# Small matrix products of a two-layer mixer kernel spread over row and column parts of TensorE

## The diff under test

The state updates and the products with the state before are issued in an order in which neighbours use other row halves and column halves of TensorE's array. The products inside a chunk are cut to the two diagonal 64 x 64 blocks. MLA's rotary products take 64 rows (before: 128 rows, with a key copy whose other half was set to zero by GpSimd), two heads on the two row halves; the zeroing and its wait go, and ScalarE copies the key once. NSA's products with the probabilities take 256 moving columns where they took two times 128. The decay sums (2 moving columns) and the scores against compressed keys (16 moving columns) are each cut into four products with 32 output rows, on the four column quarters.

```diff
@@ -275,7 +275,7 @@
         QnT, KnT = zt("QnT", 24576, [P, 8, SEQ]), zt("KnT", 32768, [P, 8, SEQ])
         Vm, zc = zt("Vm", 40960, [P, NT, 1024]), zt("zc", 40960, [P, NT, 1104])
         qr, QrT = zt("qr", 49792, [P, NT, 512]), zt("QrT", 53888, [P, 4, SEQ])
-        KrZ = zt("KrZ", 49792, [P, 2, SEQ])
+        KrT = zt("KrT", 49792, [P, SEQ])
         loga, kinv, E1 = zt("loga", 24576, [P, NT, 512]), zt("kinv", 28672, [P, NT, 512]), zt("E1", 32768, [P, NT, 512])
         qdT, kiT = zt("qdT", 36864, [P, 4, SEQ]), zt("kiT", 40960, [P, 4, SEQ])
         SS, oT = zt("SS", 45056, [P, 4, 3, P]), zt("oT", 51200, [P, 512])
@@ -496,8 +496,6 @@
                 dst = rsd[:, NORMS.index(name), :] if name in NORMS else pwo[:, 0:w]
                 pool.tensor_tensor(dst, pwi[:, 0:w], mhalf[:, 0:w], ALU.pow).then_inc(pw_done, 1)
                 if name == "cqkv":
-                    pool.wait_ge(qrt_ps, 1)
-                    pool.memset(KrZ[:, :, :], 0.0).then_inc(kz_ok, 1)
                     pool.wait_ge(gu_ps, 1)
                     pool.wait_ge(ge_v, 1)
                     pool.memset(AT[0][:, :, :], 0.0)
@@ -620,13 +618,14 @@
                     for b in range(2):
                         hd = 2 * t + b
                         for m in range(NT):
-                            o = MB[:, b, m * P:m * P + (m + 1) * P]
-                            mm(o, QnT[:, hd, m * P:(m + 1) * P], KnT[:, hd, 0:(m + 1) * P],
-                               start=True, stop=False)
-
-
-                            last = mm(o, QrT[:, t, m * P:(m + 1) * P], KrZ[:, b, 0:(m + 1) * P],
-                                      start=False, stop=True)
+                            mm(MB[:, b, m * P:m * P + (m + 1) * P], QnT[:, hd, m * P:(m + 1) * P],
+                               KnT[:, hd, 0:(m + 1) * P], start=(m == 0), stop=False, skip_group_check=True)
+
+                    for m in range(NT):
+                        for b in range(2):
+                            r = slice(64 * b, 64 * b + 64)
+                            last = mm(MB[:, b, m * P:m * P + (m + 1) * P], QrT[r, t, m * P:(m + 1) * P],
+                                      KrT[r, 0:(m + 1) * P], start=False, stop=True, skip_group_check=True)
                     last.then_inc(s_done, 1)
 
 
@@ -639,14 +638,12 @@
                     g, j = (t - 2) // 4, (t - 2) % 4
                     pe.wait_ge(pt_sb, MLA_STEPS + t - 1)
                     pe.wait_ge(pct_sb, g + 1)
-                    for m in range(NT):
-                        o = MB[:, 2, m * P:(m + 1) * P]
-                        mm(o, VB[:, g, j, :], PcT[:, g % 2, m * P:(m + 1) * P], start=True, stop=False)
-                        for b, v in enumerate((vs, vw)):
-                            for kt in range(m + 1):
-                                p0 = (m + kt) * P
-                                last = mm(o, v[:, kt, g * P:(g + 1) * P], PT1[:, b, p0:p0 + P],
-                                          start=False, stop=(b == 1 and kt == m))
+                    mm(MB[:, 2, 0:SEQ], VB[:, g, j, :], PcT[:, g % 2, :], start=True, stop=False)
+                    for b, v in enumerate((vs, vw)):
+                        mm(MB[:, 2, 0:SEQ], v[:, 0, g * P:(g + 1) * P], PT1[:, b, 0:SEQ], start=False, stop=False)
+                    for b, v in enumerate((vs, vw)):
+                        last = mm(MB[:, 2, P:SEQ], v[:, 1, g * P:(g + 1) * P], PT1[:, b, SEQ:3 * P],
+                                  start=False, stop=b == 1)
                     last.then_inc(pv_done, 1)
                 if t in CP_STEP:
                     pe.wait_ge(cs_ok, CP_STEP[t] + 1)
@@ -707,31 +704,35 @@
                     four_heads(lambda b: MB[:, 2 + b, :], lambda c, m: kinv[:, m, c * P:(c + 1) * P]).then_inc(gt_ps, 1)
                 if k == 3:
                     pe.wait_ge(gt_sb, 1)
-                    for c in (0, 2, 1):
-                        r = slice(64 * (c % 2), 64 * (c % 2) + 64)
-                        if c == 1:
+                    for half in range(2):
+                        if half:
                             pstep(last)
-                        for hd in range(8):
-                            pr, rr = pair_of(hd)
-                            last = mm(MB[rr, pr, c * P:(c + 1) * P], kg[r, c // 2, hd * 64:(hd + 1) * 64],
-                               vg[r, c // 2, hd * P:(hd + 1) * P], start=True, stop=True)
+                        for c, p0 in ((0, 0), (1, 2), (0, 1), (1, 3), (2, 0), (2, 1)):
+                            r = slice(64 * (c % 2), 64 * (c % 2) + 64)
+                            p0 = (p0 + 2 * half) % 4
+                            for hd in (2 * p0, 2 * p0 + 1):
+                                pr, rr = pair_of(hd)
+                                last = mm(MB[rr, pr, c * P:(c + 1) * P], kg[r, c // 2, hd * 64:(hd + 1) * 64],
+                                          vg[r, c // 2, hd * P:(hd + 1) * P], start=True, stop=True)
                     for pr in range(4):
                         for m in range(NT):
                             o = 384 + 4 * pr + 2 * m
-                            last = mm(MB[:, 0, o:o + 2], loga[:, m, pr * P:(pr + 1) * P], endm[:, 0:P:64],
-                                      start=True, stop=True)
+                            for r in range(0, P, 32):
+                                last = mm(MB[r:r + 32, 0, o:o + 2], loga[:, m, pr * P + r:pr * P + r + 32],
+                                          endm[:, 0:P:64], start=True, stop=True)
                     last.then_inc(gu_ps, 1)
                 if k == 4:
                     pe.wait_ge(gs_ok, 1)
-                    for odd in range(2):
-                        if odd:
+                    for k in range(8):
+                        if k == 4:
                             pstep(last)
-                        for m in range(NT):
-                            for hd in range(odd, 8, 2):
-                                pr, rr = pair_of(hd)
-                                last = mm(MB[:, 2 * m + hd // 4, (hd % 4) * P:(hd % 4 + 1) * P],
-                                          kiT[rr, pr, m * P:(m + 1) * P], qdT[rr, pr, m * P:(m + 1) * P],
-                                          start=True, stop=True)
+                        for odd in range(2):
+                            m, hd = (k // 4 + odd) % 2, 2 * (k % 4) + odd
+                            pr, rr = pair_of(hd)
+                            for o in (0, 64):
+                                c = slice(m * P + o, m * P + o + 64)
+                                last = mm(MB[o:o + 64, 2 * m + hd // 4, (hd % 4) * P + o:(hd % 4) * P + o + 64],
+                                          kiT[rr, pr, c], qdT[rr, pr, c], start=True, stop=True)
                     last.then_inc(at_ps, 1)
                 if k == 5:
                     pe.wait_ge(at_ok, 1)
@@ -741,17 +742,18 @@
                             e = hd % 4
                             mm(MB[:, 2 * m + hd // 4, e * P:(e + 1) * P], AT[m][:, hd // 4, e * P:(e + 1) * P],
                                vg[:, m, hd * P:(hd + 1) * P], start=(e == 0), stop=False, skip_group_check=True)
-                    for odd in range(2):
-                        if odd:
+                    for k in range(8):
+                        if k == 4:
                             pstep(last)
-                        for hd in range(odd, 8, 2):
+                        x = 2 * (k % 4)
+                        turn = [(1, x), (2, x + 1), (3, x + 1)] if k < 4 else [(1, x + 1), (2, x), (3, x)]
+                        for c, hd in turn:
                             pr, rr = pair_of(hd)
                             e = hd % 4
-                            for c in range(1, 4):
-                                q = slice(64 * (c % 2), 64 * (c % 2) + 64)
-                                last = mm(MB[q, 2 * (c // 2) + hd // 4, e * P:(e + 1) * P],
-                                          qdT[rr, pr, c * 64:(c + 1) * 64], SS[rr, pr, c - 1, :],
-                                          start=False, stop=True, skip_group_check=True)
+                            q = slice(64 * (c % 2), 64 * (c % 2) + 64)
+                            last = mm(MB[q, 2 * (c // 2) + hd // 4, e * P:(e + 1) * P],
+                                      qdT[rr, pr, c * 64:(c + 1) * 64], SS[rr, pr, c - 1, :],
+                                      start=False, stop=True, skip_group_check=True)
                     last.then_inc(go_ps, 1)
 
             def nsa_op(op, g):
@@ -766,8 +768,9 @@
                     for m in range(NT):
                         for j in range(4):
                             o = m * 64 + j * 16
-                            last = mm(PG[:, ob, 0, o:o + 16], QT[:, g % 2, j, m * P:(m + 1) * P],
-                                      KcT[:, g, 0:16], start=True, stop=True)
+                            for r in range(0, P, 32):
+                                last = mm(PG[r:r + 32, ob, 0, o:o + 16], QT[:, g % 2, j, m * P + r:m * P + r + 32],
```

(7 more changed lines are left out.)

## The program it belongs to

```python
# GLA
b = cumsum(log_a, chunk); b_end = b[..., -1:, :]
q_dec, k_inv, k_end = qf * exp(b), kf * exp(-b), kf * exp(b_end - b)
attn = where(causal, einsum('bhnid,bhnjd->bhnij', q_dec, k_inv), 0)   # 64 x 64 in a chunk
upd = einsum('bhnjd,bhnjv->bhndv', k_end, vf)
decay = exp(b_end)
s_prev = scan(s -> decay * s + upd)
o = attn @ v + einsum('bhnid,bhndv->bhniv', q_dec, s_prev)
# MLA
s = (q_nope @ k_nope^T + q_rope @ k_rope^T) * scale        # causal softmax, then P @ v
# NSA
s_cmp = q @ k_cmp^T                                        # 256 x 16 for each head
o = g0 * P_cmp @ v_cmp + g1 * P_sel @ v_sel + g2 * P_win @ v_win
```

## Baseline

| what | before |
|---|---|
| time, median of 3 (lowest to highest) | 2452.49 us (2452.15 to 2452.54) |
| profiled execution, its time / its span | 2452.12 / 2450.4 us |
| TensorE products (PE), busy | 2420.3 us (99%) |
| VectorE / ScalarE / GpSimd busy | 1458.2 (60%) / 1048.0 (43%) / 21.0 us (1%) |
| TensorE on the chain that ended last | 97% |
| of it the large products, line 542 | 88% in one memory, 1% in the other |
| granted clock of TensorE | 0.998 |

### Its profile

One profiled execution on the slowest core, in us unless ns is written; L12 is line 12 of the kernel. 1 busy time (PEld: TensorE's weight loads), 2 busy tenths in 40 slices (PEclk: granted clock), 3 DMA queues, 4 the chain that ended last, 5 costly groups with the idle time before them and its releaser, 6 DMA issues.

```text
span 2450.4 us, 29070 instructions
## 1 busy us (share of the span) xinstructions
PE 2420.3 (99%) x11512; PEld 2029.5 (83%) x11512; DVE 1458.2 (60%) x1476; ACT 1048.0 (43%) x1004; POOL 21.0 (1%) x39
## 2 busy tenths in 40 slices
PE   7999999999999999999999999999999999999999
PEld 7887888888888888888888888888888888888887
DVE  4654656664466545656676586566654566446575
ACT  5444345343344433445444355464343443334453
POOL 0000100000000000000000000000000000000000
PEclk9999999999999999999999999999999999999999
DMA  7554456665556555556555633456655665565464
GB/s 225 182 173 125 141 188 208 190 196 192 194 189 193 192 197 190 178 179 224 181 184 184 216 104 104 159 190 198 196 189 189 193 199 188 191 190 194 169 219 137
DMA packets 226960, 448.94 MB, mean 183 GB/s; under 512 B 7961, under 2 KB 19233, under 8 KB 225586
## 3 DMA queue, kind: packets, MB, share of 16 engines
q1 hardware_dynamic: 225218, 440.72, 55.1%
q10 hardware_dynamic: 1648, 6.89, 0.8%
HBM read 445.48 MB, written 2.10 MB: 183 GB/s over the span
## 4 chain that ended last, share of the span: by engine, by line
PE 97%; DVE 2%; ACT 1%; issue 0%; DMA 0%; ACTq 0%; DVEq 0%
PE PG L542 88%; PE MB L542 1%; PE MB L868 1%; PE MB L648 1%; PE MB L666 1%; PE MB L676 0%; ACT whl L1046 0%; PE MB L526 0%; DVE whl L1466 0%; PE MB L644 0%; PE PG L769 0%; PE MB L685 0%; PE PG L586 0%; PE PG L587 0%; PE PG L588 0%
## 5 line engine op out<-in xcount | busy, mean ns | idle before, releaser
L1466 DVE TENSOR_TENSOR whl<-raw,whl 128x2048 fp32r<-128x2048 f32 (+4 forms) x435 | 955.8, 2198 | 811.5 <-ACT whl L1046 811.4
L1046 ACT ACTIVATE whl<-raw 128x2048 fp32r<-128x2048 f32 (+4 forms) x435 | 800.9, 1841 | 1167.3 <-PE PG L542 1151.5
L542 PE MATMUL PG<-whl,XBh 128*128 128x512 f32 (+1 forms) x3376 | 797.3, 386 | 1.7 <-ACT XBh L1054 0.8
L542 PE MATMUL PG<-whl,XAh 128*128 128x512 f32 (+1 forms) x3136 | 745.6, 388 | 3.1 <-ACT whl L1046 2.2
L542 PEld LDWEIGHTS PG<-whl,XBh 128*128 128x128 f32 x3376 | 624.7, 188 | 128.2 <-issue 1.7
L542 PEld LDWEIGHTS PG<-whl,XAh 128*128 128x128 f32 x3136 | 586.4, 189 | 119.4 <-ACT whl L1046 2.6
L542 PE MATMUL PG<-whl,XBl 128*128 128x512 f32 (+1 forms) x1688 | 412.5, 386 | 0.0
L542 PE MATMUL PG<-whl,XAl 128*128 128x512 f32 (+1 forms) x1568 | 383.5, 386 | 0.0
L542 PEld LDWEIGHTS PG<-whl,XBl 128*128 128x128 f32 x1688 | 313.1, 188 | 63.1
L542 PEld LDWEIGHTS PG<-whl,XAl 128*128 128x128 f32 x1568 | 292.1, 188 | 57.2
L2030 DVE STREAM_TRANSPOSE HT<-Hb 32x256 f32<-32x256 f32 x256 | 111.5, 436 | 4.1
(11 more groups left out here) (337 smaller groups left out, 1065.3 us busy)
## 6 DMA issues: line engine op xcount, KB each, us to landing
raw<-in_ffn_w_gate SPq DMA_DIRECT2D x88, 1024.0 KB, 5.2
raw<-in_ffn_w_up SPq DMA_DIRECT2D x88, 1024.0 KB, 5.2
raw<-in_ffn_w_down SPq DMA_DIRECT2D x64, 1024.0 KB, 5.1
raw<-in_nsa_w_in SPq DMA_DIRECT2D x36, 1024.0 KB, 5.0
raw<-in_ple_w_gate SPq DMA_DIRECT2D x32, 1024.0 KB, 5.1
raw<-in_ab_w_in SPq DMA_DIRECT2D x24, 1024.0 KB, 5.3
raw<-in_ffn_w_down SPq DMA_DIRECT2D x32, 768.0 KB, 4.4
raw<-in_ab_w_out SPq DMA_DIRECT2D x16, 1024.0 KB, 5.1
```

What stands on the lines that cost most here:

```text
L542: return mm(bank(m), X[x][:, chunk, m * P:(m + 1) * P], w[:, k, c * ncol:(c + 1) * ncol], start=x == 0 and w is wh and c == 0 and pos in ( ...
L1046: A(wh[:, place % 2, 0:w], raw[:, place, 0:w], ACT.Copy).then_inc(hi_ready, 1)
L1466: V.tensor_tensor(wl[:, k, 0:w], raw[:, place, 0:w], wh[:, k, 0:w].bitcast(F32), ALU.subtract).then_inc(lo_ready, 1)
```

## Timing with the edit

The edit saved 0.5% of the run time.

The changed kernel takes 2439.38 us (2439.21 to 2439.47, 4 runs) where the kernel before took 2452.32 us in the same comparison (2452.03 to 2452.54, 4 runs): a ratio of 0.995, 95% interval 0.9939 to 0.9962, or 12.9 us less. The profiled executions differ by 12.9 us of span as well.

The account below looks back on a forecast made before the run. TensorE was taken to bound the kernel (97% of the chain, busy 99% of the span). Terms 1.5 + 2.2 + 2.0 + 2.6 - 1.4 - 0.1 = 6.8 us off 2452.5 gave 2445.7 us, 8 times in 10 between 2441.5 and 2450.

Parts of the forecast that it names:

- state updates on four quadrants: In GLA, 48 update instructions at 64 ns, 3.06 us in all, would take about 32 ns each: 1.5 us saved.
- products inside chunks: In GLA, 32 instructions taking 4.1 us become 64 with half the rows, columns and outputs, about 30 ns each: 2.2 us saved.
- products with the state: In GLA, 48 products at 81 ns, 3.9 us in all, run three quadrants at a time at 40 ns: 2.0 us saved.
- MLA's rotary products: In MLA, two heads side by side on row halves take 0.65 us a step, not 1.3; four steps save 2.6 us.
- compressed scores on quarters: In NSA, 64 instructions at 32 ns make 2.05 us against 1.69 for 16; over four groups a loss of 1.4 us.
- decay sums on quarters: In GLA, 64 instructions for 16 come out about even, 2.05 us against 1.9 before: counted as a loss of 0.1 us.
- NSA's products with probabilities: In NSA, these move as many columns as before, so nothing is saved.
- the price of a quarter product: 32 ns an instruction, taken from the only products then on column quarters (line 839), which have 128 moving columns.
- cheaper quarters: Fewer moving columns may make a quarter cheaper than 32 ns, turning the compressed scores' loss into a gain; no size given.

## Looking back

### Why the prediction was wrong

It had the direction, and it had what bounds the kernel: TensorE's line, from which the small products' time comes off almost whole (in GLA the stretches lost 6.55 + 1.43 us and the stage 7.97; in NSA 0.4 us went into longer waits of TensorE). It put the gain at 6.8 us, and 12.9 us were measured. "Quarters" are the decay sums and compressed scores that were cut into four products of 32 output rows. Term by term, in us saved (GLA's terms from the starts of its stretches, those of MLA and NSA from the length of their stages):

| term | predicted | measured |
|---|---|---|
| state updates on four quadrants | 1.5 | 0.9 |
| products inside chunks | 2.2 | 2.7 |
| products with the state | 2.0 | 1.7 |
| MLA's rotary products | 2.6 | 1.1 |
| compressed scores on quarters | -1.4 | 3.5 |
| decay sums on quarters | -0.1 | 1.3 |
| NSA's products with probabilities | 0 | 0.4 |
| clock after the decay sums | 0 | 1.4 |

**The main cause of the 12.9 us.** Small products that stood one after another on TensorE now run beside each other on parts of its array. With the quarters taken back from the changed kernel, the rest of the change (halves, quadrants, the cut inside chunks, NSA's wider products) still gave 8.3 us by the stages of the traces, 1.4 of them the clock's; the quarters gave 4.65 us on top of that (1.14 in GLA, 3.51 in NSA). With the quarter cuts alone put into the kernel before, it gained 6.3 us; nearly all of the difference is the clock's cost, which neither of these two traces has behind the decay sums. The updates and the products with the state kept their number and shape and changed only their order, so what they gained is the order's. Inside chunks, 0.9 of the 2.7 us come from the cut to 64 x 64, which halves the weight columns and the moving columns of an instruction but not, as the prediction had it, its rows (64*64 64x64 where it was 64*128 64x128).

**The step that failed: the price of a quarter product.** The prediction took 32 ns an instruction from the only products that ran on quarters before, expected 64 of them to take 2.05 us where 16 whole ones took 1.69, and booked a loss. Measured were 10 ns an instruction, 0.66 us for the 64 with 16 moving columns and 0.64 us for those with 2. The products that the price was taken from also go through the quarters in turn with 32 weight columns, but they have 128 moving columns, which take about 108 ns to pass (an instruction with 256 took 215 ns in the kernel before); four side by side make 27 ns each, so their price fits that of the columns passing and not of a quarter as such. The term to size was the weight load: a whole product with 16 moving columns costs 106 ns, nearly as much as one with 128, so the moving columns do not set its price, and the load of its 128 weight columns is what is left. With the same quarter instructions issued all of one quarter, then all of the next, they took 28 to 29 ns on the mean, about a quarter of 106, for 32 weight columns; on quarters in turn four of them with their loads took 41 ns, and the price fell to 10 ns each. The Trainium skill, "TensorE: Matmul & The Clock Gate", section "LDWEIGHTS (loading the stationary operand)", has the load's time go by the columns of the weights, at P / 1.2 ns, which by its formula is an estimate of 107 ns for 128 columns and 27 ns for 32. The trace agrees with that rule, at 106 and 28 to 29 ns. The prediction named cheaper quarters as a possibility and left it out of its sum and its range.

**MLA's rotary products, too high by 1.5 us.** The prediction had their two heads side by side on row halves take half of 1.3 us in each of four steps. The halves overlap as assumed: two instructions start together, and the products inside chunks, with row halves in turn and nothing else changed, took 2.32 us where they took 4.09 in line. But the rotary stretch took 0.85 us instead of 0.65, and the products ahead of it 1.41 instead of 1.3; a whole step, with the start of the large products behind it, saved 0.26 us (4.45 to 4.19) and not 0.65. The waits of weight loads in the kernel after name part of it (waiting line, releaser, us in total, times, longest):

```profile
PEld PG L772 <- issue: 1.4, 4, 0.4
...
PEld MB L627 <- issue: 1.3, 4, 0.3
```

The first loads on row halves (L627) and on quarters (L772) wait 0.3 to 0.4 us each time, with the products ahead still running, where the kernel before has no such wait on its rotary products or scores. About 0.1 us is lost on the way in and 0.2 in the stretch itself, its first load and the way back; that leaves 0.1 for the large product behind it. That these losses come from the change of the array's division was not tested alone. The Trainium skill, "TensorEngine Tiling (Array Packing)", section "Key Properties", says that a change of the tiling mode drains TensorE. These waits fit that.

**The updates, too high by 0.6 us.** The prediction put all 48 instructions on four quadrants at 32 ns. The diff has them in two halves of 24, with a wait between, and takes their rows by chunk (`64 * (c % 2)`): chunks 0 and 2 stand on one row half and only chunk 1 on the other. So in each half 16 instructions find neighbours on all four quadrants and eight run in pairs. In the trace of the kernel after the first 16 have started 0.48 us after the first, 30 ns each, but the 24 take 1.09 us on the mean where 32 ns an instruction would make 0.77.

**The clock, not foreseen.** After the slow updates and the slow decay sums, 5.0 us together, the granted clock of the kernel before stood at 0.50 for about 3 us, and the large products there took 1.43 us more. With only the decay sums short it stayed at 1.00, and with only the updates short as well. This rests on one trace of each kernel, so why the clock fell, and whether it falls there in every execution, stays open. That MLA fell short by about what the clock brought is chance, and it leaves nearly the whole miss of 6.1 us to the quarters (4.9 in the scores, 1.4 in the decay sums).

### What to carry to other kernels

In this kernel a product with few moving columns cost about its weight load, so price it by the columns of its weights; cutting it into quarters paid only where neighbours stood on different quarters (10 ns an instruction in turn, 28 to 29 in line, 106 whole). Take a price from a row whose limit is the same, not only from one of the same shape of array. Count how many neighbours each part of the array really gets: two thirds of the updates stood on one row half. Add a toll where the division of the array changes between stretches (0.4 us a step for MLA's row halves, about 0.1 a stretch for NSA's quarters), and look at the granted clock right behind a run of small products, because what they cost may stand in the large ones.

### What the runs showed of the hardware that was not expected

- Four quarter products side by side, with their loads, took 41 ns together (0.66 us for 64 instructions).
- In the trace of the kernel before the clock fell to 1.2 GHz right behind the small products of GLA's gap 3, although TensorE had not been waiting there for anything but its own products; in the traces with either of the two parts of that gap shortened it stayed at 2.4 GHz. What brings it down was not tested further.
- Two rotary instructions started together also where they were issued head by head, four instructions to a head; that these two are of the two heads is read from their starts alone, since the trace does not name the half. Runs of 16 instructions on one quarter gained little from the next quarter's run (28 to 29 ns an instruction).
